# A third kind of expert job, for 129 to 160 tokens, and the first eight jobs written out

**Profile.** The page is one execution under the profiler, slowest core; times in us unless marked ns, Lnnn a source line. Parts: engine busy times, 40 slices in busy tenths (PEclk is TensorE's granted clock), DMA queues, the critical chain, the costliest instruction groups (busy, mean ns, idle before and its releaser), DMA issues.

```text
span 1471.1 us, 16933 instructions
## 1 busy us (share of the span) xinstructions
PE 1360.9 (93%) x6252; PEld 877.8 (60%) x6253; DVE 645.1 (44%) x651; ACT 531.5 (36%) x584; POOL 11.5 (1%) x24
## 2 busy tenths in 40 slices
PE   7999999998987998888999999997988999997977
PEld 5777888887775333326788788533324888533323
DVE  5655445446554200106987888300202898300200
ACT  4644443434442000005677677100002677100000
POOL 0010000000000000000000000000000000000000
PEclk9999999999996999999999999999998999999999
DMA  9276555554035999999999779999999989999996
GB/s 338 99 113 219 196 175 196 190 180 157 1 116 230 363 408 412 413 411 410 375 385 411 304 294 410 388 411 409 413 409 412 412 319 410 390 412 408 413 410 267
DMA packets 125289, 466.60 MB, mean 317 GB/s; under 512 B 7447, under 2 KB 9623, under 8 KB 107192
## 3 DMA queue, kind: packets, MB, share of 16 engines
q1 hardware_dynamic: 124112, 462.63, 80.6%
q0 software_dynamic: 1120, 3.25, 1.6%
q10 hardware_dynamic: 8, 0.00, 0.0%
HBM read 464.81 MB, written 1.05 MB: 317 GB/s over the span
## 4 chain that ended last, share of the span: by engine, by line
PE 72%; DMA 19%; DVE 3%; issue 2%; ACT 2%; SPq 2%; ACTq 0%; DVEq 0%
PE bank L504 69%; DMA raw<-in_e_down_dram 6%; DMA raw<-in_e_gate_dram 5%; DMA probsT<-in_e_up_dram 3%; DMA posT<-in_e_gate_dram 3%; DMA side<-in_e_gate_dram 2%; SPq L341 2%; DVE wlo L1273 1%; ACT whi L979 1%; PE bank L853 1%; PE bank L808 1%; PE bank L527 1%; PE bank L698 0%; ACT hT_hi L1017 0%; DVE hT_lo L1273 0%
## 5 line engine op out<-in xcount | busy, mean ns | idle before, releaser
L504 PE MATMUL bank<-whi,hT_hi 128*128 128x512 f32 (+1 forms) x1056 | 367.1, 396 | 18.7 <-DVE hT_lo L1273 6.9
L1273 DVE TENSOR_TENSOR wlo<-raw,whi 128x2048 fp32r<-128x2048 f32 (+1 forms) x124 | 281.4, 2274 | 122.6 <-ACT whi L979 122.1
L504 PE MATMUL bank<-raw,zs 128*64 128x512 f32 x1008 | 285.9, 604 | 15.6 <-DMA raw<-in_e_gate_dram 7.8
L979 ACT ACTIVATE whi<-raw 128x2048 fp32r<-128x2048 f32 x122 | 233.3, 1917 | 134.3 <-PE bank L504 134.3
L504 PE MATMUL bank<-wlo,hT_hi 128*128 128x512 f32 (+1 forms) x720 | 280.2, 389 | 0.0
L1273 DVE TENSOR_TENSOR probs<-bank,zs 64x512 f32<-64x512 f32 x42 | 27.7, 683 | 512.4 <-PE bank L504 392.2
L504 PEld LDWEIGHTS bank<-whi,hT_hi 128*128 128x128 f32 x1056 | 204.0, 193 | 65.6 <-issue 14.5
L504 PE MATMUL bank<-whi,actT 128*128 128x512 f32 x560 | 176.9, 392 | 0.9 <-DVE actT L1273 0.9
L504 PEld LDWEIGHTS bank<-raw,zs 128*64 128x64 f32 x1008 | 86.8, 138 | 137.7 <-issue 108.2
L504 PE MATMUL bank<-side,zs 128*64 128x512 f32 (+1 forms) x416 | 154.1, 593 | 12.3 <-DMA raw<-in_e_gate_dram 5.7
L504 PEld LDWEIGHTS bank<-wlo,hT_hi 128*128 128x128 f32 x720 | 138.6, 192 | 27.0 <-issue 0.7
(11 more groups left out here) (167 smaller groups left out, 1108.7 us busy)
## 6 DMA issues: line engine op xcount, KB each, us to landing
raw<-in_e_down_dram SPq DMA_DIRECT2D x90, 1024.0 KB, 13.7
raw<-in_e_gate_dram SPq DMA_DIRECT2D x63, 1024.0 KB, 13.9
side<-in_e_gate_dram SPq DMA_DIRECT2D x36, 1024.0 KB, 14.0
raw<-in_e_up_dram SPq DMA_DIRECT2D x36, 1024.0 KB, 18.1
cst<-in_e_up_dram SPq DMA_DIRECT2D x27, 1024.0 KB, 12.9
side<-in_e_up_dram SPq DMA_DIRECT2D x27, 1024.0 KB, 16.8
probsT<-in_e_up_dram SPq DMA_DIRECT2D x18, 1024.0 KB, 17.4
posT<-in_e_gate_dram SPq DMA_DIRECT2D x18, 1024.0 KB, 18.1
```

Of the source, the lines that this page charges most:

```text
L504: return nc.tensor.matmul(o, a, b, start=start, stop=stop)
L979: nc.scalar.activation(whi[:, off % SPL, :], src, ACT.Copy).then_inc(hi_ready, count)
L1273: return nc.vector.tensor_tensor(o, a, b, op)
```

**Old kernel.**

- time, median of 3 runs (lowest to highest): 1479.82 us (1472.72 to 1479.97)
- the profiled execution: its own time, its span: 1472.96 us, 1471.1 us
- granted TensorE clock, mean over the span: 0.978
- TensorE busy, its weight loads: 1360.9 us (93%), 877.8 us (60%)
- VectorE, ScalarE busy: 645.1 us (44%), 531.5 us (36%)
- read from HBM over the span: 464.81 MB
- share of the chain of waits: TensorE, DMA: 72%, 19%
- product of the small jobs (64 x 512 on VectorE): 42 times

**Reference program.**

```python
def swiglu(h, w_gate, w_up, w_down):
    return (jax.nn.silu(h @ w_gate) * (h @ w_up)) @ w_down

def moe_swiglu(h, w_router, e_gate, e_up, e_down):     # D_FF = 3584, N_EXPERTS = 8, TOP_K = 2
    t = h.reshape(B * S, D)                            # 256 tokens x 1024
    logits = (t @ w_router).astype(jnp.float32)
    top_vals, top_idx = lax.top_k(logits, TOP_K)
    top_w = jax.nn.softmax(top_vals, axis=-1)
    gates = jnp.sum(jax.nn.one_hot(top_idx, N_EXPERTS, dtype=jnp.float32) * top_w[..., None], axis=1)
    out = jnp.zeros_like(t)
    for e in range(N_EXPERTS):
        out = out + gates[:, e:e + 1].astype(t.dtype) * swiglu(t, e_gate[e], e_up[e], e_down[e])
    return out.reshape(B, S, D)
```

**Change tried.** A third kind of job (2) takes up to 160 tokens of one expert: 128 as a large job does, and a tail of up to 32 in plain f32 on a quarter of the rows, from the same granules. Only an expert with over 160 tokens now gets a second job. The first eight jobs are written out for each engine, and only what is over eight is looped. ScalarE and VectorE make both forms of x (`xF` for small jobs, `xT` for large ones) and split the first two granules for every job, ahead of the branch; a small job waits for these two splits within its first granules. Left out below are declarations, the new constants (`QUAR` is 32, `FULL` 160, `SLOTS` 256, `HALFP` 64, `HALVES` 2, 2, 2, 1) and the selection matrices of the tail.

```diff
             first, rest = range(NSLOT), range(NSLOT, JOBG)
             job_loads(0, weights(0), first)
             njobs = read_jobs(sp)
-            with sp.Fori(0, njobs - 1) as n:
-                job_loads(n, weights(expert_of(n)), rest)
-                job_loads(n + 1, weights(expert_of(n + 1)), first)
-            job_loads(njobs - 1, weights(expert_of(njobs - 1)), rest)
+            job_loads(0, weights(0), rest)
+            for n in range(1, NE):
+                job_loads(n, weights(expert_of(n)), range(JOBG))
+            with sp.If(njobs > NE):
+                with sp.Fori(NE, njobs) as n:
+                    w = weights(expert_of(n))
+                    job_loads(n, w, first)
+                    job_loads(n, w, rest)
...
+                                    if (s, q, h, kk, v) == (0, 0, 1, 1, 1):
+                                        pe.wait_ge(lo_ready, n * JOBG + moe_base + 2)
...
+            def tailed(n, scatter_last, gather_next, y_free):
+                base = n * JOBG + moe_base
+                def gu_main(s, q, v):
+                    i = GU[s][q] + v
+                    pe.wait_ge(lo_ready, base + i + 1)
+                    ks = 2 if s < 3 else 4
+                    for h in range(HALVES[s]):
+                        for kk in range(ks):
+                            k = ks * q + kk
+                            m = mm3(bank[2 * (1 - v) + h][:], xT[:, k, :, 0], xT[:, k, :, 1],
+                                    *block_of(i % SPL, kk * HALVES[s] + h), k == 0, k == KD - 1)
+                        if v and k == KD - 1 and h < HALVES[s] - 1:
+                            m.then_inc(fh_s, 1)
+                    return m
+                def gu_tail(s, q):
+                    w = [wait_landed(n, GU[s][q] + v) for v in range(2)]
+                    ks = 2 if s < 3 else 4
+                    for kk in range(ks):
+                        k = ks * q + kk
+                        for v in range(2):
+                            for h in range(HALVES[s]):
+                                at_ = kk * 512 * HALVES[s] + h * 512
+                                row = (2 * v + h) * QUAR
+                                m = mm(bank[6][row:row + QUAR, :], xtail[:, k, :], w[v][:, at_:at_ + 512],
+                                       k == 0, k == KD - 1)
+                    return m
+                def gu(s):
+                    if s == 0:
+                        pe.wait_ge(xlo_s, n * 2 + 2)
+                        pe.wait_ge(ta_s, n * TAIL_ACT + 1)
+                    gu_main(s, 0, 0)
+                    if s == 0:
+                        y_free()
+                    else:
+                        pe.wait_ge(ta_s, n * TAIL_ACT + 2 * s + 1)
+                    gu_tail(s, 0).then_inc(w_used, 1)
+                    if s:
+                        pe.wait_ge(mo.lo, n * CHUNKS + 2 * s)
+                    gu_main(s, 0, 1).then_inc(w_used, 1)
+                    for q in range(1, len(GU[s])):
+                        m = gu_tail(s, q)
+                        if q == len(GU[s]) - 1:
+                            m.then_inc(tp_s, 1)
+                        for v in range(2):
+                            gu_main(s, q, v).then_inc(w_used, 1)
+                def act_T(s):
+                    for h in range(HALVES[s]):
+                        pe.wait_ge(mo.act, n * CHUNKS + 2 * s + h + 1)
+                        for b in range(4):
+                            m = nc.tensor.transpose(bank[h if s < 3 else 1][:, b * P:(b + 1) * P],
+                                                    down_rows(actg[:, h, :], b), ident)
+                        m.then_inc(mo.T, 1)
+                    pe.wait_ge(td_s, n * TAIL_DVE + s + 1)
+                    for b in range(4):
+                        m = nc.tensor.transpose(bank[6][:, b * P:(b + 1) * P], down_rows(actgT, b), ident)
+                    m.then_inc(tp_s, 1)
+                def down_tail(s, d):
+                    i = DN[s][d]
+                    w = wait_landed(n, i)
+                    pe.wait_ge(ta_s, n * TAIL_ACT + 2 * s + 3)
+                    col = (d // 2) * QUAR
+                    for c in range(2):
+                        for kk in range(2):
+                            row = (2 * c + kk) * QUAR
+                            m = mm(bank[7][row:row + QUAR, :], actFT[:, 2 * (d % 2) + kk, col:col + QUAR],
+                                   w[:, (2 * kk + c) * 512:(2 * kk + c + 1) * 512], i == DN[0][0], i == JOBG - 1)
+                    return m
+                def down_main(s, d):
+                    i, h = DN[s][d], d // 2
+                    pe.wait_ge(lo_ready, base + i + 1)
+                    pe.wait_ge(mo.lo, n * CHUNKS + 2 * s + h + 1)
+                    for kk in range(2):
+                        b = 2 * (d % 2) + kk
+                        for c in range(2):
+                            m = mm3(bank[4 + c][:], actThi[:, h, b, :], actTlo[:, h, b, :], *block_of(i % SPL, 2 * kk + c),
+                                    i == DN[0][0] and kk == 0, i == JOBG - 1 and kk == 1)
+                    m.then_inc(w_used, 1)
+                for k in range(KD):
+                    for t in range(TT):
+                        m = mm(bank[2][:, k * QUAR:(k + 1) * QUAR], hs[:, t, k * P:(k + 1) * P], selGT[:, t, :],
+                               t == 0, t == TT - 1)
+                m.then_inc(tp_s, 1)
+                scatter_last()
+                gu(0)
+                act_T(0)
+                for s in range(1, STRIPS):
+                    gu(s)
+                    for d in range(4):
+                        down_tail(s - 1, d)
+                        down_main(s - 1, d)
+                    act_T(s)
+                gather_next(0)
+                pe.wait_ge(mo.lo, n * CHUNKS + CHUNKS)
+                gather_next(1)
+                for d in range(2):
+                    m = down_tail(STRIPS - 1, d)
+                m.then_inc(tp_s, 1)
+                for d in range(2):
+                    down_main(STRIPS - 1, d)
+                pe.wait_ge(ta_s, n * TAIL_ACT + TAIL_ACT)
+                for t in range(TT):
+                    for c in range(2):
+                        rows_ = slice(c * HALFP, (c + 1) * HALFP)
+                        mm(bank[(2, 3, 6, 7)[2 * t + c]][:], selST[rows_, t * P:(t + 1) * P], ytail[rows_, :],
+                           True, True).then_inc(tsc_s, 1)
...
-            with pe.Fori(0, njobs) as n:
-                wide = read_wide(pe, n)
+            def job(n):
+                kind = read_kind(pe, n)
...
+                with pe.If(kind == 1):
+                    tail_added()
                     pe.wait_ge(xlo_s, n * 2 + 2)
                     large(n, scatter_last, gather_next, y_free)
+                    no_tail()
                 with pe.Else():
-                    pe.wait_ge(xlo_s, n * 2 + 2)
-                    small(n, scatter_last, gather_next, y_free)
+                    with pe.If(kind == 2):
+                        tail_added()
+                        tailed(n, scatter_last, gather_next, y_free)
+                    with pe.Else():
+                        pe.wait_ge(xlo_s, n * 2 + 2)
+                        small(n, scatter_last, gather_next, y_free)
+                        no_tail()
+            for n in range(NE):
+                job(n)
+            with pe.If(njobs > NE):
+                with pe.Fori(NE, njobs) as n:
+                    job(n)
             pe.wait_ge(yc_s, njobs * 2 + 2)
...
-                hi(0)
-                for half in range(2):
-                    x_hi(n, half)
-                hi(1)
...
+            def tailed(n, start):
+                base = n * JOBG + moe_base
...
+                def silu(s):
+                    rows_ = HALVES[s] * QUAR
+                    act.wait_ge(tp_s, n * TAIL_PE + 2 * s + 2)
+                    nc.scalar.activation(sgT[0:rows_, :], bank[6][HALFP:HALFP + rows_, :], ACT.Silu).then_inc(ta_s, 1)
+                    for h in range(HALVES[s]):
+                        strip_done(n, s, h)
+                        nc.scalar.activation(actg[:, h, :], bank[h][:], ACT.Silu).then_inc(mo.silu, 1)
...
+                act.wait_ge(xhi_s, n * 2 + 2)
+                act.wait_ge(tp_s, n * TAIL_PE + 1)
+                copy(xtail.rearrange("p k s -> p (k s)"), bank[2][:, 0:KD * QUAR], ta_s)
+                start()
+                for s in range(STRIPS):
+                    at_ = GU[s][-1] + 2
+                    done = at_ + (3 if s == 0 else 6)
+                    if s == 0:
+                        hi(*range(2, at_ + 2))
+                    silu(s)
+                    hi(*range(at_ + 2, min(done, JOBG)))
+                    actT(s)
+                    if s + 1 < STRIPS:
+                        hi(*range(done, GU[s + 1][-1] + 4))
+                act.wait_ge(tp_s, n * TAIL_PE + TAIL_PE)
+                copy(ytail, bank[7][:], ta_s)
...
+                for half in range(2):
```

(220 more changed lines are left out.)

19 lines of the change are left out of this document (9 added, 10 removed).

**Effect.** Run time stayed within half a per cent, up by 0.31%.

| | before | changed |
|---|---|---|
| median of 20 runs | 1475.16 us | 1479.04 us |
| ratio to before (95% interval) | | 1.0031 (1.0017 to 1.0045) |
| span of the profiled execution | 1471.1 us | 1486.7 us |
| read from HBM | 464.81 MB | 420.77 MB |
| TensorE's issue gaps in the expert stage | 7.9 us in 2 | 72.0 us in 7 |

One whole reading of an expert is gone (44.04 MB), and the kernel is 0.3% slower. The profiled execution is the slowest of the 20 after and nearly the fastest before: the pair differs by 15.6 us where the medians differ by 3.9, and about 7 us of that had come about before the expert stage began (the table of jobs is first read at 474.4 us, at 467.6 before).

The account below looks back on a forecast made before the run. Small jobs were taken as bound by weight transfers, large ones by TensorE. From the profiled 1472.96 us, -107 for the ninth job, +57 for the tail and +4 for splits gave 1427; predicted 1426 us, range 1406 to 1452.

Parts of the forecast that it names:

- The big expert has 129 to 160 tokens, so the ninth job goes: Expert stage: with 129 to 160 tokens, the ninth job and its second reading of the weights vanish, -107 us.
- The tail's products, 42 and 3 us: Tailed job on TensorE: 336 plain products nearer 125 ns each, 42 us, plus 3 for the last strip.
- Gather, transposes, copies, scatter and waits of the tail: Tailed job: these steps and the waits for them take about 12 us, all on TensorE.
- Splits and both forms of x ahead of the branch: Each job's start: TensorE delayed 2 to 5 us; hidden in small jobs, about 2 us stay per large one, +4.
- Unrolling changes nothing that shows: Expert stage: writing out the jobs instead of looping them was claimed to have no visible effect; no us assigned.
- The strongest way to slower: Expert stage: over 160 tokens keeps the ninth job and adds the tail, about 1530 us; chance of slower 0.12.

**Why the prediction was wrong.**

It said 1426 us, and the changed kernel takes 1479 us, 0.3% more than before. It expected the expert stage to get 46 us shorter, and in the profiled pair the stage got 8.8 us longer. Of these 55 us, 25 lie in the six jobs whose work is the same, 18 in the tailed job (the one of the third kind) and 12 in the last job.

**Main cause.** TensorE's code for one job became about twice as long, and at the start of six of the eight jobs TensorE stood waiting for instructions: 72.0 us in all, against 7.9 before. With two kinds of job the program has 774 TensorE instructions for each job (8371 less 2177, over the 8 jobs written out), with three 1532 (15262 less 3004, over 8). With the third kind's body put into TensorE's loop and never taken, the kernel took 1511.25 us against 1474.19 without it, ratios to before of 1.0259 and 1.0018: 2.4%, or 36 us over nine jobs, for no work at all. Its gaps rose by 69 us, from 8.8 to 78.2, so about half of that shows in the time. A body of a few instructions in the same place cost nothing that can be told (1475.13 us). The Trainium skill, Runtime: NRT & Kernel Launch, section "Instruction fetch mechanics", says that a taken branch to a target outside the window at hand has to fetch its page before anything runs. The runs agree: the jump that passed over the long body waited 17.8 us where the one over the short body waited 4.3 us, and the instruction queues moved 1.34 MB instead of 0.75 MB. The same section gives that as one reason to prefer full unrolling. Here the branches stay when the loop is written out, and the measurement decides: with its two kinds of job and the first eight jobs written out, the kernel before took 1502.86 us, 1.8% more.

**Step by step.**

- *The big expert has 129 to 160 tokens, so the ninth job goes: -107 us.* Right. There are eight jobs, and 44.04 MB less is read. The last two jobs together fell by 95.2 us and not by 107, as the one that is now last starts with a gap of 14.8 us, 12.5 of it behind the reading of the table.
- *The tail's products, 42 and 3 us.* Right in size. In a full strip the step of 144 products and 33.39 us became one of 240 and 46.42 us: 13.03 us for 96 more, 136 ns each, where 125 had been estimated; at that price 336 make 46 us. Within a block four did run side by side as hoped, four in 427 to 430 ns or 107 ns each; the changes between the two forms of product make up the rest. In the last strip, where half of them run two side by side, 64 more took 12.36 us, 3.7 above that price, so that all come to some 49 us (an estimate).
- *Gather, transposes, copies, scatter and waits of the tail: 12 us.* Too small. The tailed job took 75.3 us more than the large job in its place, so beside the 49 us of products there are 26. TensorE stood still for 12.0 of them: 9.2 us of gaps in the issue of instructions (a further 2.1 lie ahead of the reading of the table) and 2.8 waiting for VectorE ahead of the first transposes. Gathering the tail's tokens took 7.0, its transposes 2.3 and its scatter 1.6. The rest, about 3, was not traced to a step; the clock granted in the job's first 56 us was 0.82.
- *Splits and both forms of x ahead of the branch: +4 us.* Right: 1.0018 for them alone, with nine jobs, is 2.7 us, and the interval runs from -1 to 6 us.
- *"Unrolling changes nothing that shows."* This is the step that failed. The prediction counted the work of the third kind and put the new form of the program at nothing: it had no term for the length of the code, which every job passes through or over, whatever its kind. The six jobs with the same work as before grew by 28.7 us together. For the writing out alone the runs differ. It cost the kernel with two kinds 26 us. With three kinds, the same bodies looped again took the same time (1.003 against 1.0031). There TensorE's gaps fell to 55.8 us, while ScalarE's waits for instructions rose from 6.7 to 60.9 us.

**The sum by the runs,** each as a ratio to before: 1.0018 with two kinds looped and the splits made ahead of the branch; 1.0259 with the third body in TensorE's loop unused (+36 us); 1.0030 once it is used and ScalarE and VectorE have it too (-34 us); 1.0031 with the first eight jobs written out as well (nothing). The -34 us holds three things that no run separates: one job of 107 us and its gap gone, the tail's work, and ScalarE's and VectorE's own waits for instructions. What is shown is that two steps of nearly the same size stand against each other, the job that went and the code that came.

**The strongest way to slower** that was named, an expert with over 160 tokens, did not come about.

**What stays open.** Whether a third kind in short code would keep the saving was not tried. What ScalarE's and VectorE's longer code costs by itself was not measured; in the loop with three kinds, gaps of 5.1 to 5.5 us in ScalarE's queue stand in the chain of waits at five jobs. Putting the small job's body first took its entry gaps out of the chain and still made the kernel slower (1489.94 us); the transfers had hidden a part of those gaps, and gaps of 10.5 us came in ahead of each of the two large jobs, one of 14.4 us ahead of the tailed one and one of 4.1 us at the end. How they add up to the difference was not taken apart.

**What to carry to other kernels.**

A body added to a branch inside a loop can be paid for by the passes that do not take it. In the loop that showed with 1532 TensorE instructions for each job and not with 774: count the instructions of the busiest engine for one pass, before and after, beside the work. The cheapest test is the new body put in and never taken. Where "issue" ends TensorE's waits, look at the DMA queues that carry instructions: they moved 0.71 to 0.75 MB in the kernels without this trouble and 1.25 to 1.97 MB in those with it. Look at the other engines too, as ScalarE waited for its own instructions in the loop with three kinds.

**What the runs showed of the hardware.**

- In the loop with two kinds TensorE went from a large job to a small one, through the end of the loop and over the large body, in 0.3 us: it had read the table of jobs at 1260.7 us, while the last products ran until 1264.2. In the changed kernel, at the same place, it read the table 2.3 us after the last product and started 12.5 us after that.
- A loop is no guarantee against fetching: the looped form with three kinds moved more bytes of instructions (1.97 MB) than the written-out one (1.57 MB). With the unused body on TensorE alone only the first of the two instruction queues moved more (0.62 to 1.21 MB); looped with three kinds instead of written out, the second moved twice the bytes (0.36 to 0.72 MB), and ScalarE's waits for instructions grew from 6.7 to 60.9 us.
- Gaps cost clock as well: TensorE's granted clock was 0.50 to 0.71 of full speed in them. It was 0.50, the lower of its two levels (1.2 of 2.4 GHz), for the first 4 us behind the gaps at 1028 and 1369 us, and the first products there took 1.09 us each where the steady ones took 0.59.
- Plain f32 products onto 32 rows, four of them onto different quarters, started every 107 ns within a block (four in 427 to 430 ns), and onto 64 rows, two side by side, every 210 to 217 ns: twice the rate. A block of 16 onto quarters held TensorE for 1.85 us, 116 ns each, and in the whole step, with the changes between the two forms, each cost 136 ns. Their weight loads took 108 and 137 ns.
